# Weight blocks of a two-layer trunk loaded in pairs of 1 MB instead of singly

**Trace summary.** How to read it: one execution, slowest core, us unless ns; L and a number is a source line. 1 busy time by engine, 2 the same in 40 slices (tenths; PEclk the granted TensorE clock), 3 DMA queues, 4 the chain that set the end, 5 groups by cost and what they waited for, 6 DMA issues and landing times.

```text
span 1091.1 us, 20446 instructions
## 1 busy us (share of the span) xinstructions
PE 1081.3 (99%) x8539; PEld 1058.2 (97%) x8539; DVE 701.6 (64%) x1000; ACT 595.3 (55%) x894; POOL 454.0 (42%) x251
## 2 busy tenths in 40 slices
PE   9999999999999999999999999999999999999999
PEld 8999988999999999999999998999999999999998
DVE  7698789554875555555548956795367865555543
ACT  6665665677455444444446557657774464444431
POOL 2777655664642111101176876466737321111000
PEclk9999999999999999999999999999999999999999
DMA  8745443355555766555545454344545655555552
GB/s 268 277 157 182 141 152 121 117 156 154 160 173 193 210 204 187 169 167 167 181 152 158 142 179 152 126 136 136 155 138 171 193 176 185 159 159 167 180 168 86
DMA packets 62492, 181.51 MB, mean 166 GB/s; under 512 B 16416, under 2 KB 19232, under 8 KB 61728
## 3 DMA queue, kind: packets, MB, share of 16 engines
q1 hardware_dynamic: 61392, 176.07, 51.9%
q10 hardware_dynamic: 1008, 4.13, 1.1%
HBM read 174.94 MB, written 7.27 MB: 167 GB/s over the span
## 4 chain that ended last, share of the span: by engine, by line
PE 96%; ACT 2%; issue 1%; DMA 1%; DVE 1%; POOL 0%; SPq 0%; ACTq 0%; POOLq 0%
PE ps L437 30%; PE ps L442 30%; PE ps L438 29%; DMA x<-in_x 1%; PE ps L457 0%; PE ps L481 0%; PE ps L515 0%; PE ps L742 0%; PE ps L620 0%; PE ps L565 0%; ACT zg L1100 0%; PE ps L452 0%; PE ps L641 0%; ACT work L919 0%; DVE zg L1371 0%
## 5 line engine op out<-in xcount | busy, mean ns | idle before, releaser
L437 PE MATMUL ps<-x_hi,w_hi 128*128 128x288 f32 x1952 | 584.0, 299 | 4.6 <-ACT zg L911 2.9
L438 PE MATMUL ps<-x_lo,w_hi 128*128 128x288 f32 x1952 | 575.7, 295 | 0.0
L442 PE MATMUL ps<-x_hi,w_lo 128*128 128x288 f32 x1952 | 574.0, 294 | 0.0
L900 ACT ACTIVATE w_hi<-raw 128x1024 fp32r<-128x1024 f32 x314 | 326.0, 1052 | 144.7 <-PE ps L442 129.3
L1738 POOL TENSOR_TENSOR w_lo<-raw,w_hi 128x1024 fp32r<-128x1024 f32 x129 | 333.5, 2601 | 167.8 <-ACT w_hi L900 167.5
L437 PEld LDWEIGHTS ps<-x_hi,w_hi 128*128 128x128 f32 x1952 | 365.8, 187 | 11.7 <-issue 8.9
L442 PEld LDWEIGHTS ps<-x_hi,w_lo 128*128 128x128 f32 x1952 | 367.5, 188 | 0.0
L438 PEld LDWEIGHTS ps<-x_lo,w_hi 128*128 128x128 f32 x1952 | 366.6, 188 | 0.7
L1266 DVE TENSOR_TENSOR w_lo<-raw,w_hi 128x1024 fp32r<-128x1024 f32 x185 | 230.4, 1247 | 119.0 <-ACT w_hi L900 118.9
L1762 POOL TENSOR_TENSOR work<-work,rs 128x288 f32<-128x288 f32 x44 | 35.9, 815 | 238.0 <-ACT work L1227 238.0
L442 PE MATMUL ps<-h_hi,w_lo 128*128 128x288 f32 x352 | 104.4, 296 | 0.0
(11 more groups left out here) (244 smaller groups left out, 1059.7 us busy)
## 6 DMA issues: line engine op xcount, KB each, us to landing
raw<-in_w_up SPq DMA_DIRECT2D x88, 512.0 KB, 4.3
raw<-in_w_z SPq DMA_DIRECT2D x66, 512.0 KB, 3.6
raw<-in_w_gate SPq DMA_DIRECT2D x64, 512.0 KB, 3.5
raw<-in_w_branch SPq DMA_DIRECT2D x32, 512.0 KB, 3.5
raw<-in_w_down SPq DMA_DIRECT2D x32, 512.0 KB, 3.7
raw<-in_w_out SPq DMA_DIRECT2D x16, 512.0 KB, 3.5
raw<-in_w_down SPq DMA_DIRECT2D x16, 384.0 KB, 3.2
kv<-in_state ACTq DMA_DIRECT2D x2, 1024.0 KB, 5.0
```

Source lines behind the costliest of these rows:

```text
L437: pe.matmul(out, wh, rh, start=start, stop=False)
L438: pe.matmul(out, wh, rl, start=False, stop=False)
L442: return pe.matmul(out, w_lo[:, slot, u * UNIT:(u + 1) * UNIT], rh, start=False, stop=stop)
L900: act.activation(w_hi[:, slot, :], raw[:, slot, :], ACT.Copy).then_inc(hi_done, 1)
```

**Old kernel.**

| | before |
|---|---|
| median of 3 runs | 1092.81 us (1092.56 to 1092.82) |
| the profiled execution, own time | 1092.95 us |
| the profiled execution, span | 1091.1 us |
| TensorE busy, matmuls | 1081.3 us (99%) |
| VectorE, ScalarE, GpSimd busy | 701.6 us (64%), 595.3 us (55%), 454.0 us (42%) |
| granted TensorE clock | 1.0 of full speed |
| DMA | 181.51 MB, mean 166 GB/s |

**Computes.**

```python
def trunk_layer(x, ...):                        # D_MODEL 1024, FFN_HIDDEN 2816
    xn = rmsnorm(x, norm1_g)
    z = xn @ w_in + b_in                        # 4368 columns, split over four token mixers
    o_a, o_b, o_c, o_d = ...                    # gated linear attention, gMLP, convolution, window attention
    gates = sigmoid(xn @ w_gate + b_gate)       # 4 x 1024 columns
    merged = sum(gates[i] * (o_br @ w_branch[i]) for i, o_br in enumerate((o_a, o_b, o_c, o_d)))
    x = x + merged @ w_out
    g, up = split(rmsnorm(x, norm2_g) @ w_gate_up)
    return x + (silu(g) * up) @ w_down, ...
```

**Patch.** From block 6 on, two neighbouring blocks of z, gate, branch, out and up are loaded by one DMA into two neighbouring slots of `raw`. Its issue waits for the low parts of both blocks that held the slots. The DMA adds to the semaphore of the even slot alone, and ScalarE waits for that semaphore for both blocks. The down blocks and blocks 0 to 5 are loaded singly, as before.

```diff
+def in_pair(g):
+
+    return g > 5 and g % BLOCKS < DN0
+
+
+RAW_AT, _counts = [], [0] * RING
+for _g in range(DEPTH * BLOCKS):
+    _slot = _g % RING // 2 * 2 if in_pair(_g) else _g % RING
+    if not in_pair(_g) or _g % 2 == 0:
+        _counts[_slot] += 16
+    RAW_AT.append((_slot, _counts[_slot]))
...
+            def load_pair(name, i, g):
+
+                slot = g % RING
+                if g >= RING:
+                    wait_lo(sp, g - RING)
+                    wait_lo(sp, g + 1 - RING)
+                sp.dma_start(raw[:, slot:slot + 2, :], dram[name][i:i + 2].rearrange("a p n -> p a n")).then_inc(raw_in[slot], 16)
...
                 for b in range(NZ):
-                    if g0 + b > 1:
-                        load(row("w_z", l * NZ + b), g0 + b, 8)
+                    if 1 < g0 + b < 6:
+                        load(row("w_z", b), b, 8)
+                    elif g0 + b >= 6 and b % 2 == 0:
+                        load_pair("w_z", l * NZ + b, g0 + b)
...
-                for b in range(4 * KC):
-                    load(row("w_gate", l * 4 * KC + b), g0 + G0 + b, 8)
-                for b in range(2 * KC):
-                    load(row("w_branch", l * 2 * KC + b), g0 + BR0 + b, 8)
-                for b in range(KC):
-                    load(row("w_out", l * KC + b), g0 + O0 + b, 8)
+                for b in range(0, 4 * KC, 2):
+                    load_pair("w_gate", l * 4 * KC + b, g0 + G0 + b)
+                for b in range(0, 2 * KC, 2):
+                    load_pair("w_branch", l * 2 * KC + b, g0 + BR0 + b)
+                for b in range(0, KC, 2):
+                    load_pair("w_out", l * KC + b, g0 + O0 + b)
...
                 for b in range(2 * HC):
-                    load(row("w_up", l * 2 * HC + b), g0 + U0 + b, 8)
+                    if b % 2 == 0:
+                        load_pair("w_up", l * 2 * HC + b, g0 + U0 + b)
...
                 if g < DEPTH * BLOCKS:
-                    act.wait_ge(raw_in[slot], 16 * (g // RING + 1))
+                    act.wait_ge(raw_in[RAW_AT[g][0]], RAW_AT[g][1])
                     slot_free(act, g)
                     act.activation(w_hi[:, slot, :], raw[:, slot, :], ACT.Copy).then_inc(hi_done, 1)
```

More of the change, by code:

```diff
@@ L69, in lo_on_vector @@
     return b >= LO_SWITCH or b in LO_ON_VECTOR[l]
+def in_pair(g):
[6 more added lines that the diff above has]
+    RAW_AT.append((_slot, _counts[_slot]))
+assert BLOCKS % 2 == 0 and DN0 % 2 == 0
 LO_AT = []
```

**Effect.** Change in run time: +0.85%.

| | before | after |
|---|---|---|
| median | 1092.82 us (1092.56 to 1093.20, 4 runs) | 1102.57 us (1101.01 to 1103.65, 4 runs) |
| ratio to before, 95% interval | | 1.0085 (1.0073 to 1.0096) |
| the profiled execution, own time and span | 1092.95 us, 1091.1 us | 1103.3 us, 1101.5 us |
| TensorE busy, matmuls | 1081.3 us | 1083.9 us |
| granted TensorE clock, mean | 1.0 | 0.998 |

The account below looks back on a forecast made before the run. TensorE was taken to set the time, busy for 99% of the span. Zero for the seam plus a few tenths for the rest gave 1092.8 + 0.4 = 1093.2 us, range 1092.3 to 1097.5.

Parts of the forecast that it names:

- Nothing to gain: Whole run: TensorE is busy 99% of the span and waits 0.4 us for a weight block, so larger loads gain nothing.
- The steady stages lose nothing: Up stage: lead before ScalarE shrinks to nearly nothing; ScalarE may wait some tenths, unseen by TensorE about three blocks behind.
- the stages with longer blocks have more lead: Stages other than up: their longer blocks were said to leave more lead than the up stage; no size given.
- the 0.4 us counted for everything but the seam: Rest of the kernel outside the out-to-up seam: a few tenths, added as 0.4 us to 1092.8 us.
- TensorE's distance of three blocks: Up stage: TensorE runs about three blocks behind the split, so it doesn't see ScalarE waiting some tenths.
- The seam: Out to up, once per layer: a pair landing 0.7 us later fits into 1.25 us of slack; zero for TensorE.
- The prediction's own way to slower: Out to up: first up block 4.3 us later, 1.25 us absorbed, about 3 us per layer, about 1099 us; slower 0.32.
- the larger loss: Up stage: a pair waits for two slots, landing near 407.0 against 407.1 wanted; load size adds 0.7 us or somewhat more.

**Why the prediction was wrong.**

The prediction said 1093.2 us and no measurable change; it was 1102.57 us, 0.85% slower. The main cause: with one load of 1 MB the first block of a pair can be used only once both slots were free and both blocks have landed. In the first 40 us, at the two seams from out to up (where nine stores stand ahead of the first up block) and at the second layer's entry, that lateness exceeds the lead, the time by which a block or the work behind it is ready before TensorE wants it. With single loads in those places alone and the other 120 of 131 pairs kept, the kernel took 1093.69 us, ratio 1.0004 (0.9995 to 1.0014).

- *Nothing to gain.* That TensorE sets the time and waits for weights only 0.4 us, so that larger loads can take nothing off, held: no run was faster than the kernel before. The Trainium skill, in "SBUF — State Buffer", The DMA setup-cost knee, advises for DMA-bound transfers to coalesce into the largest single transfer. This kernel isn't DMA-bound, with TensorE busy for 99%, and the traces show no gain for the loads either: 1 MB landed 4.9 us after its issue, and two loads of half of it, issued one right behind the other, had both landed after 4.86 us.
- *The steady stages lose nothing.* It said that ScalarE may wait some tenths and that TensorE, three blocks behind the split, doesn't see it. For TensorE that held: matmul by matmul, it falls no further behind the kernel before between the places named above. ScalarE waited longer than some tenths: with the 120 pairs kept, up to 2.8 us for a z block and 5.0 us for an out block.
- *The start wasn't looked at.* The failed step is the sentence that the stages with longer blocks have more lead, with the 0.4 us counted for everything but the seam: no row of the start stood behind it. The first 40 us cost 5.75 us, more than half of the loss. Block 6 was issued at 18.15 us instead of 13.44, because it now waited for the low part of block 3 too, and was split at 23.43 instead of 19.04. With single loads up to block 11 of the first layer, and all later pairs kept, the kernel took 1096.75 us.
- *What stands behind a split in ScalarE's order.* The prediction took TensorE's distance of three blocks as cover for any wait of ScalarE. But ScalarE works in the program's order, and behind the splits of blocks 6 and 10 stand the norm's square root, the emptying of a PSUM bank and the normalised parts of x, which TensorE wants at once. With all pairs kept and only those two splits put later, one behind the square root and one behind the normalised parts, the kernel took 1098.67 us, ratio 1.0048 against 1.0085. The second layer's entry, 0.84 us, wasn't foreseen either; there too the normalised parts of x stand behind a late split.
- *The seam was named, but mis-sized.* It counted a first up block 0.7 us later and zero for TensorE, with the last normalised part of x as what limits. The block came 3.4 us later: 7.90 us from issue to split behind the nine stores instead of 4.65. And what limits is the low part of the first up block, which had 1.10 us to spare. The two seams cost 2.46 and 1.34 us; in two other traces with the same pairs it was 1.6 and 1.0, and 1.9 and 0.8. The prediction's own way to slower named this place, with a block 4.3 us late and about 3 us in each layer, and set it aside. With the first two up blocks of each layer loaded singly the kernel took 1099.60 us, and the first layer's seam cost nothing; at the second layer's, half of the loss stayed, and why isn't shown.
- *The wait against the size.* The prediction called the wait for two slots the larger loss. For block 6 it was: the wait made its split 2.80 us late, the joint landing another 1.59 us. But the lead covered most of the first part. With that wait kept and two loads of 512 KB in place of one of 1 MB, the kernel took 1095.21 us, ratio 1.0025: most of the time went with the joint landing. The Trainium skill says in "Perfetto Trace Analysis", DMA Optimizations, that splitting DMAs into smaller chunks "may allow some to start sooner". Here the load itself didn't start sooner, at 18.31 instead of 18.15, but its consumer did: block 6 was split at 21.84 instead of 23.43.

**What to carry to other kernels.**

Before loads are merged, look for the places where the lead is least, the start and the seams between stages, and not at the median of a steady stage: 11 of 131 pairs made nearly all of the loss here (1093.69 us without them, 1102.57 us with them). For each such place write down what stands behind the load's consumer in that engine's order, for a late load delays all of that, also work that doesn't need it. Two loads with their own semaphores were better here than one, though they were issued together: 1095.21 us against 1102.57 us.

**What the runs showed of the hardware.**

The granted clock of TensorE fell to 0.50 (1.2 of 2.4 GHz) for 3.4 us, at 40.7 us, after two idle times of 1.98 and 2.12 us that lay 12 us apart; TensorE was back at work when it fell. It cost 1.4 us beside the 4.4 us of the waits that came ahead of it. All eight executions of the two kernels with the start in pairs and ScalarE's order unchanged (all pairs, and all but the first two up blocks) had a mean clock of 0.998. Of the 29 executions of the other four changed kernels, where each of those idle times was 1.04 us or less or gone in the trace, five had 0.997 or 0.998. The kernel before had 0.998 too, in 8 of the 27 executions timed beside the experiments, which took 1094.42 to 1094.72 us; the other 19, at 1.0, took 1092.38 to 1093.14 us. So the drop came every time with idle times of about 2 us and some of the time without a change that makes them; that they cause it isn't shown.

A load of 1 MB landed 4.9 us after its issue in the median; issued right behind the nine stores it took 7.88 us in the first layer and 6.72 us in the second. In the first layer's stretch the share of the DMA engines reads 0.94 to 1.14 (windows of the kernel after: busy us of TensorE, its weight loads, VectorE, ScalarE, GpSimd, granted clock, DMA share, GB/s):

```profile
336.00:338.00 2.00, 2.00 (x17) 2.00 (x16) 1.24 (x2) 0.00 (x0) 0.00 (x0) 1.00 1.14 254
338.00:340.00 2.00, 2.00 (x17) 2.00 (x16) 0.00 (x0) 0.00 (x0) 0.00 (x0) 1.00 0.94 332
340.00:342.00 2.00, 2.00 (x17) 2.00 (x16) 0.00 (x0) 0.34 (x1) 0.00 (x0) 1.00 1.02 420
```
